# Padding of 128 bytes between the eight tiles of the low activation parts in SBUF

### What does this kernel compute?

```python
D_MODEL = 1024; SEQ = 256; DEPTH = 2; DEPTH_2 = 4; D_FF = 2816
...
    for i in range(DEPTH):                     # first stack
        a = rms_norm(h, attn_norm[i])
        proj = a @ w_in[i]
        ...
        h = h + mix @ w_out[i]
        f = rms_norm(h, ffn_norm[i])
        h = h + (jax.nn.silu(f @ w_ffn_gate[i]) * (f @ w_ffn_up[i])) @ w_ffn_down[i]
        h = h + jax.nn.sigmoid(h @ ple_w_gate[i]) * (p[i] @ ple_w_proj[i])
...
    for i in range(DEPTH_2):                   # second stack
        h = modulate(rms_norm_2(x, norm_gain[i, 0]), sh1, sc1)
        ...
        x = x + g1 * y
        h = modulate(rms_norm_2(x, norm_gain[i, 1]), sh2, sc2)
        x = x + g2 * swiglu(h, ffn_w_gate[i], ffn_w_up[i], ffn_w_down[i])
```

### What does the change do?

`h_lo` is allocated with 32 more fp32 columns in each of its eight tiles, and the kernel uses the first 256 of them, so that tile k starts at byte 1152 k of the tensor in each partition instead of byte 1024 k. `h_hi` stays as it was. Every instruction, its order, its shape and its waits stay; only addresses differ. The tensor takes 1,024 bytes more in each partition, and what is allocated after it (`w_hi`, `w_lo` and the constants among it) is allocated behind those bytes. `w_lo` already has 128 bytes behind each of its tiles.

```diff
         h_hi = sb("h_hi", [P, KT, S], F32R)
-        h_lo = sb("h_lo", [P, KT, S], F32R)
+        h_lo = sb("h_lo", [P, KT, S + 32], F32R)[:, :, 0:S]
         cum = sb("cum", [P, 8])
         wend = sb("wend", [P, 4])
         w_hi = sb("w_hi", [P, PART_DOWN + 1, D], F32R)
         w_lo = sb("w_lo", [P, PART_DOWN + 1, D + 32], F32R)[:, :, 0:D]
```

### What does the profiler show before the change?

One profiled execution on the slowest core, in us unless ns is written; L12 is line 12 of the kernel. 1 busy time (PEld: TensorE's weight loads), 2 busy tenths in 40 slices (PEclk: granted clock), 3 DMA queues, 4 the chain that ended last, 5 costly groups with the idle time before them and its releaser, 6 DMA issues.

```text
span 2205.4 us, 44603 instructions
## 1 busy us (share of the span) xinstructions
PE 2105.9 (95%) x17278; PEld 1998.8 (91%) x17278; DVE 1566.6 (71%) x2508; ACT 1155.0 (52%) x2157; POOL 0.2 (0%) x4
## 2 busy tenths in 40 slices
PE   7899999998999999999999999999998999999999
PEld 6788899987888999898999887999887999898999
DVE  6586688765857887666888666888776885666554
ACT  4455455544555555665455555555565554655443
POOL 0000000000000000000000000000000000000000
PEclk9999999999999999999999999999999999999999
DMA  5465499845544998643999534799634996642665
GB/s 150 122 165 155 144 306 313 263 116 132 154 144 150 318 311 259 173 128 92 291 315 308 153 116 134 232 314 312 170 88 144 306 314 202 170 124 88 196 193 153
DMA packets 546490, 436.50 MB, mean 198 GB/s; under 512 B 27680, under 2 KB 472264, under 8 KB 546248
## 3 DMA queue, kind: packets, MB, share of 16 engines
q1 hardware_dynamic: 545208, 433.16, 65.0%
q10 hardware_dynamic: 1168, 1.77, 0.3%
HBM read 433.82 MB, written 1.05 MB: 197 GB/s over the span
## 4 chain that ended last, share of the span: by engine, by line
PE 79%; DVE 10%; ACT 5%; DMA 3%; issue 1%; DVEq 1%; SPq 1%; ACTq 0%
PE bank L732 13%; PE bank L734 12%; PE bank L733 12%; PE acc L732 8%; PE acc L733 7%; PE acc L734 7%; PE bank L953 2%; DVE w_lo L1957 2%; ACT w_hi L1406 2%; PE bank L1275 1%; DVE head_work L1907 1%; PE bank L802 1%; PE bank L801 1%; PE bank L805 1%; PE bank L963 1%
## 5 line engine op out<-in xcount | busy, mean ns | idle before, releaser
L1406 ACT ACTIVATE w_hi<-wslot 128x1024 fp32r<-128x1024 f32 x606 | 630.0, 1056 | 479.8 <-PE acc L734 186.5
L732 PE MATMUL bank<-h_hi,w_hi 128*128 128x256 f32 x2784 | 785.0, 282 | 12.7 <-DVE w_lo L1957 4.9
L734 PE MATMUL bank<-h_hi,w_lo 128*128 128x256 f32 x2784 | 771.0, 277 | 0.0
L733 PE MATMUL bank<-h_lo,w_hi 128*128 128x256 f32 x2784 | 770.8, 277 | 0.0
L1957 DVE TENSOR_TENSOR w_lo<-wslot,w_hi 128x1024 fp32r<-128x1024 f32 x412 | 494.4, 1221 | 179.2 <-ACT w_hi L1406 178.3
L732 PEld LDWEIGHTS bank<-h_hi,w_hi 128*128 128x128 f32 x2784 | 523.9, 188 | 28.5 <-DVE w_lo L2047 10.2
L733 PEld LDWEIGHTS bank<-h_lo,w_hi 128*128 128x128 f32 x2784 | 524.2, 188 | 2.2 <-issue 1.7
L734 PEld LDWEIGHTS bank<-h_hi,w_lo 128*128 128x128 f32 x2784 | 524.0, 188 | 0.0
L732 PE MATMUL acc<-mid_hi,w_hi 128*128 128x256 f32 x1120 | 315.5, 282 | 7.3 <-DVE mid_lo L2499 4.1
L733 PE MATMUL acc<-mid_lo,w_hi 128*128 128x256 f32 x1120 | 309.8, 277 | 0.0
L734 PE MATMUL acc<-mid_hi,w_lo 128*128 128x256 f32 x1120 | 309.6, 276 | 0.0
(11 more groups left out here) (295 smaller groups left out, 3033.6 us busy)
## 6 DMA issues: line engine op xcount, KB each, us to landing
wslot<-in_ada_w_dram SPq DMA_DIRECT2D x192, 512.0 KB, 5.9
wslot<-in_ffn_w_gate_dram SPq DMA_DIRECT2D x88, 512.0 KB, 4.9
wslot<-in_ffn_w_up_dram SPq DMA_DIRECT2D x88, 512.0 KB, 5.5
wslot<-in_ffn_w_down_dram SPq DMA_DIRECT2D x88, 512.0 KB, 4.3
wslot<-in_w_in_dram SPq DMA_DIRECT2D x72, 512.0 KB, 5.3
wslot<-in_sb_w_in_dram SPq DMA_DIRECT2D x48, 512.0 KB, 4.8
wslot<-in_w_ffn_gate_dram SPq DMA_DIRECT2D x44, 512.0 KB, 5.0
wslot<-in_w_ffn_up_dram SPq DMA_DIRECT2D x44, 512.0 KB, 5.6
```

The lines of the kernel that those rows point to most:

```text
L732: pe.matmul(dst, w_hi[:, w, cols], hi, start=start, stop=False, skip_group_check=True)
L733: pe.matmul(dst, w_hi[:, w, cols], lo, start=False, stop=False, skip_group_check=True)
L734: return pe.matmul(dst, w_lo[:, w, cols], hi, start=False, stop=stop, skip_group_check=True)
L1406: return act.activation(dst, src, ACT.Copy)
```

### What were the times without the change?

| | before |
|---|---|
| time, median of 3 runs | 2203.46 us (2201.32 to 2204.95) |
| the profiled execution's own time | 2207.14 us |
| its span in the trace | 2205.4 us |
| TensorE matmul busy | 2105.9 us (95%), 17278 matmuls |
| TensorE weight load busy | 1998.8 us (91%) |
| VectorE busy | 1566.6 us (71%) |
| ScalarE busy | 1155.0 us (52%) |
| mean granted TensorE clock | 0.991 of full speed |
| DMA | 436.50 MB, mean 198 GB/s |

### What was predicted before the run?

The prediction took TensorE's matmul stream to bound the kernel, with only the operand-read pace open to change. Its sum was 0 us, with a doubt of 9 us either way: 2203 us, between 2189 and 2214 us 8 times in 10.

### Did it help?

The edit cost 1.8% of the run time.

The changed kernel takes 2243.8 us (median of 4 runs, 2242.66 to 2248.05), and the kernel before, in the same comparison, 2204.2 us. The ratio is 1.0179 (95% interval 1.0162 to 1.0196), so the kernel is slower by 39.6 us.

What follows compares the result with a forecast made beforehand.

Steps and rivals of the forecast that it cites:

- That TensorE bounds the kernel there: In the feed-forward layers matmuls follow without a gap and are 79% of the chain that ended last; no size of its own.
- the rows give little sign that this pace hangs on addresses: Profile rows of feed-forward matmuls: steady 113.3 ns starts while tile addresses move on, so the change was put at 0 us.
- the steps of 1024 bytes between activation tiles and of 512 bytes between weight columns: Over 24 feed-forward matmuls from 352.32 to 355.04 us addresses move so, yet each triple keeps to 340 ns.
- The other streamed tiles looked at: Down product reading mid_hi and mid_lo: 21 matmuls from 357.53 to 359.91 us, again 113.3 ns apart.
- The way to a slower end that the prediction named: New h_lo offset or later tensors' move conflicts with weight reads: 9 us, about 2213 us; slower by over 0.2%: chance 0.20.
- 4 ns on 2784 matmuls: Matmuls streaming h_lo: gap of 276 against 280 ns for h_lo loaded as weights, 11 us in all.
- The other half of that sentence: Moving all tensors behind h_lo by 1,024 bytes might bring the weight-read conflict, with the same 9 us, about 2213 us.
- The factor of 79%: TensorE matmul share of the chain that ended last, used to cut 11 us on the h_lo matmuls to 9 us.

### Why was the prediction wrong?

The main cause: a stream of 256-column matmuls, each with its own weight load, runs at one of two paces on TensorE, 113.3 or some 117 to 118 ns from start to start, and the start of the streamed tile against the start of the weights, within 256 bytes, decides whether the slow pace can last. The padding moved every second low tile by 128 bytes within 256, and the mean distance on the products with h_hi and h_lo went from 113.8 to 117.5 ns. Each trace has 60 long unbroken streams (48 or more of these matmuls with no distance of 135 ns); none of them ends at the slow pace before, and all 60 do after. Three comparisons show that it is this difference, and not the spacing or the activations' own place. With the low tiles moved by 128 bytes and no padding at all the kernel took 2252.51 us; moved by 256 or 512 bytes, 2204.38 and 2202.87 us. With all streamed activations moved by 128 bytes it took 2245.02 us. With the weights moved by those 128 bytes as well, 2205.67 us.

Point by point:

- That TensorE bounds the kernel there, and that the change could act only through the pace of its operand reads, was right. The chain's TensorE share rose from 79% to 82%, and VectorE's writes of the low tiles kept their 685 ns.
- The step that failed is the reading that "the rows give little sign that this pace hangs on addresses", by which the change was put at 0 us; it cost 39.6 us. The reading rested on the steps of 1024 bytes between activation tiles and of 512 bytes between weight columns, which left the pace alone. Both are multiples of 256 bytes, so those rows could not show a dependence within 256 bytes. The other streamed tiles looked at, those of the down product, lie at the same place within 256 bytes too, and so bore no witness. The low weights do differ by 128 bytes from unit to unit without a price that the trace before shows; the prediction took that as a sign for the streamed tiles as well, and for them it does not hold.
- The way to a slower end that the prediction named, a new offset that conflicts with the weight reads, fits what was measured as to its kind (that it is the reads is not shown), but its size was too small. It was priced at 4 ns on 2784 matmuls, times 79%, 9 us, giving 2213 us. The cost per matmul was about right, by luck, since the 4 ns came from another comparison (the low tile streamed against the low tile loaded as weights); measured, it is 117.5 less 113.8, 3.7 ns. The count was not right: the slow pace, once entered, stays for the neighbours on the high tile and passes into the down product. About 8,770 distances on the high and low tiles gave 31.6 us and 3,270 of the down product 8.2 us. The other half of that sentence, that the move of all later tensors by 1,024 bytes might do it, is refuted: with that move alone the kernel took 2205.21 us.
- The factor of 79% was wrong as well. The time by which the stream grew, 39.8 us, went into the span nearly whole (37.3 us in the traces), and in the stretches that were compared, where 516 matmuls took the place of 531, TensorE does not idle at all.

The Trainium skill, page "TensorE: Matmul & The Clock Gate", section "Back-to-back issue gap", gives N / 2.4 + 2.5 ns for the isolated gap behind one matmul at the full clock; worked out from that for 256 columns, an estimate is 109.2 ns. It says that in a stream of weight loads and matmuls both set the spacing; no run here shows how they share it. The traces show 113.3 and about 117.8 ns for the same instructions at full granted clock, and the measurement decides.

What stays open: why moving the weights alone by 128 bytes cost 1.0% and moving the activations alone 1.8%, though both leave the same difference within 256 bytes. In the first of them some layers ran at the quick pace (528 matmuls in a stretch of 60 us) and others at the slow one (510), and 14 of its 60 long streams end slow against 49 of 60 in the second. Within 512 bytes the two layouts do differ, by 256 (192 and 448); no run tells whether that is the reason. Which of the three products on a tile is held up, and by what, the records do not tell; nor was any offset tried that is not a multiple of 128 bytes.

### What carries over to other kernels?

Where TensorE streams without a gap, treat the start of a streamed tile against the start of the weights, within 256 bytes, as a parameter of the kernel: here 128 bytes of it cost between 1.0% and 2.1%, and 1.8% in the change itself. A tile spacing that is a multiple of 256 bytes keeps the difference the same for all tiles; padding by 128 bytes does not. Steadiness of the pace over many tiles proves nothing about addresses if all of them lie at the same place within that span, so look first at which residues the rows cover.

### What did the runs show of the hardware that was not expected?

- The same matmuls with the same addresses run at either of two paces. With all activations moved by 128 bytes, 42 matmuls ran 113.3 ns apart, four narrow matmuls broke the stream, and the ones behind ran 117.8 ns apart.
- Which of the two a stream comes back to depends on the layout: none of the 60 long streams of the kernel before ends slow, though 5 start so, and all 60 of the changed kernel do, though 41 start quick. With only the low tiles moved, the down product, whose tiles had not moved, was back at 113.3 ns within about six matmuls of such a break. In the changed kernel the down product that followed a slow stream without a break stayed at 117.9 ns for its 24 matmuls, at unchanged addresses within 256 bytes.
- The kernel before has slow stretches too: 91% of its distances on the high and low tiles are under 115.5 ns, and 20% in the changed kernel.
